# Expert stage of an encoder layer: gather ahead of the bias table's clearing, and the last expert's rows joined to resident sums by products

### Which function is being tuned?

```python
def moe(x2d, router_w, router_b, w_up, b_up, w_down, b_down):
    logits = (x2d @ router_w + router_b).astype(jnp.float32)
    top_val, top_idx = lax.top_k(logits, TOP_K)          # TOP_K = 4 of 32
    gates = jax.nn.softmax(top_val, axis=-1)
    ...
    def expert_block(args):
        xb, e = args                                     # 128 rows of one expert
        hcat = xb @ w_up[e] + b_up[e]
        return clamped_swiglu(hcat) @ w_down[e] + b_down[e]
    ...
    contrib = g_s[:, None].astype(x2d.dtype) * y_buf[dest]
    return jax.ops.segment_sum(contrib, tok_s, num_segments=M)

# in the layer:  h = h + moe(hn, ...);  then  out = rmsnorm(h, final_norm_w)
```

### Which lines change?

- Start: GpSimd clears only the gather's target; the bias table is cleared by VectorE. The stores of sums wait for the first gather. The first weight products wait for half of the turned rows instead of all, and the fourth own-bias product and the second expert's row numbers come between them.
- Last expert: its second half is turned ahead of slot 9 instead of behind it, and the gated part is taken ahead of slot 11's split. The overflow tables are computed in three parts between the splits of the last block instead of behind it.
- End: the sums of the 31 experts before are read back as soon as the 31st scatter is done. The last expert's gated rows are split into a high and a low part and multiplied with a one-hot matrix (slot by token), which puts them in token order in the eight banks; VectorE adds them to the resident sums. The last expert isn't scattered.

```diff
+        y_half = lambda tile, i: tile[:, 4 * i:4 * i + 4, :].rearrange("p k s -> p (k s)")
+
+        def pool_scatter(pool, n, B, it, par):
             pool.wait_ge(tod, 2 * n + 2)
             for k in ("D0", "D1"):
                 pool.wait_ge(B.free_sem((par, k)), B.after(it, (par, k)))
@@ -2273,10 +2281,11 @@
             pool.indirect_dma_start(out=acc_dram, out_offset=bass.IndirectOffsetOnAxis(ap=to_row[:, par:par + 1], axis=0),
                                     in_=y[:, :], in_offset=None, bounds_check=T + P - 1, oob_is_err=True,
                                     compute_op=ALU.add).then_inc(scattered, 16)
-            if not last:
+            if B is main:
                 pool.wait_ge(scattered, 16 * n + 16)
-            if not last and B is main:
                 pool.sem_inc(rows_out, 1)
+            else:
+                pool.wait_ge(scattered, 16 * n)
...
             slot_matmuls(pe, n, 8, B, it, keys, a_hi, a_lo, 0)
+            if not nxt:
+                pe.wait_ge(actd, 2 * n + 2)
+                pe_turn(pe, B, it, (par, "A1"), an, 1)
             slot_matmuls(pe, n, 9, B, it, keys, a_hi, a_lo, 2)
...
             act.sem_inc(used[3], 1)
+            if not nxt:
+                act_gated(act, B, it, par, 1)
...
-            act.wait_ge(rows_out, n + 1)
+            last = B is main and not nxt
+            if not last:
+                act.wait_ge(rows_out, n + 1)
             act.wait_ge(tod, 2 * n + 2)
             for i in range(2):
                 key = (par, f"D{i}")
                 act.wait_ge(B.fill_sem(key), B.count(it, key))
                 if i == 1:
                     act.sem_inc(used[3], 1)
-                act.activation(y[:, 512 * i:512 * i + 512], B.tile(key)[:, :], ACT.Identity, scale=gslot[:, par:par + 1])\
-                   .then_inc(B.free_sem(key), 1)
+                if last:
+                    act.activation(y_half(X_hi[1], i), B.tile(key)[:, :], ACT.Identity, scale=gslot[:, par:par + 1])\
+                       .then_inc(y_hi_done, 1)
+                else:
+                    act.activation(y[:, 512 * i:512 * i + 512], B.tile(key)[:, :], ACT.Identity, scale=gslot[:, par:par + 1])\
+                       .then_inc(B.free_sem(key), 1)
 
         def dve_block(dve, n, e, B, it, par, nxt, nxt2):
             lo = lambda *js: [split_lo(dve, n, j) for j in js]
-            lo(7, 8)
+            last = B is main and not nxt
+            lo(7)
+            if last:
+                overflow_counts(dve)
+            lo(8)
+            if last:
+                overflow_tables(dve)
             take_lo(dve, B, it, (par, "A0"), a_hi, a_lo, 0, hi_a, 2 * n + 1)
             lo(9)
+            if not nxt:
+                dve_swiglu(dve, n, B, it, par, 1, 0)
+                dve_swiglu(dve, n, B, it, par, 1, 1)
+                lo(10)
+                take_lo(dve, B, it, (par, "A1"), a_hi, a_lo, 1, hi_a, 2 * n + 2)
+                lo(11)
+                if last:
+                    overflow_ends(dve)
+                    last_rows(dve, n, B, it, par)
...
-            pool_scatter(pool, n, B, it, par, B is main and not nxt)
+            if B is main and not nxt:
+                for k in ("D0", "D1"):
+                    pool.wait_ge(B.free_sem((par, k)), B.after(it, (par, k)))
+            else:
+                pool_scatter(pool, n, B, it, par)
...
-            own_bias(3)
-            for i in range(2):
-                pe.wait_ge(pro.free_sem((0, f"X{i}")), pro.after(0, (0, f"X{i}")))
-            pe_meta(pe, 1, 1, pro, 0, (1, "M"))
             keys = [(0, "U00"), (0, "U01")]
             for j in range(4):
+                if j % 2 == 0:
+                    half = (0, f"X{j // 2}")
+                    pe.wait_ge(pro.free_sem(half), pro.after(0, half))
                 slot_matmuls(pe, 0, j, pro, 0, keys, X_hi[0], X_lo[0], 2 * j)
+                if j == 0:
+                    pe_meta(pe, 1, 1, pro, 0, (1, "M"))
+                if j == 1:
+                    own_bias(3)
             pe.wait_ge(bd_done, NT)
             biases(pe, 0, pro, 0, 0, main, 0, 0)
...
-        def overflow(dve):
+        def last_rows(dve, n, B, it, par):
+            dve.wait_ge(tokd, E)
+            dve.tensor_scalar(onehot[:, :], iota[:, 0:T], -1.0, tokf[:, 0:1], ALU.add, ALU.is_equal).then_inc(onehot_done, 1)
+            dve.wait_ge(tod, 2 * n + 2)
+            for i in range(2):
+                dve.wait_ge(y_hi_done, i + 1)
+                dve.scalar_tensor_tensor(out=y_half(X_lo[1], i), in0=B.tile((par, f"D{i}"))[:, :], scalar=gslot[:, par:par + 1],
+                                         in1=y_half(X_hi[1], i).bitcast(F32), op0=ALU.mult, op1=ALU.subtract)\
+                   .then_inc(B.free_sem((par, f"D{i}")), 1)
+
+        def overflow_counts(dve):
...
+        def overflow_tables(dve):
+            ch = Chain(dve, och, 1, 7)
...
+        def overflow_ends(dve):
+            ch = Chain(dve, och, 1, 11)
...
             dve_sel(dve, 0, 0, 0)
+            dve.memset(biasb[:, :, :], 0.0).then_inc(bias_clear, 1)
             dve_rows(dve, 0, pro, 0, (0, "M"))
...
             own_bias(1)
+            split_lo(dve, 0, 1)
             for i in range(2):
                 take_lo(dve, pro, 0, (0, f"X{i}"), X_hi[0], X_lo[0], i, hi_x, i + 1)
-            split_lo(dve, 0, 1)
+            split_lo(dve, 0, 2)
             dve_rows(dve, 1, pro, 0, (1, "M"))
-            split_lo(dve, 0, 2)
             own_bias(2)
...
-            if what == "dve":
-                overflow(eng)
...
+            sp.wait_ge(gathered, 16)
             store_sums(0, 0)
             store_sums(0, T)
             store_sums(1, P)
...
             load_block(sp, E - 1, E - 1, False)
+            ad = acc_dram[0:T, :].rearrange("(t p) d -> p t d", p=P)
+            sp.wait_ge(scattered, 16 * (E - 1))
+            for t in range(NT):
+                sp.dma_start(x[:, t, :], ad[:, t, :]).then_inc(sums_in[t], 16)
...
-            sp.wait_ge(scattered, 16 * E)
-            sp.wait_ge(overflowed, 1)
-            ad = acc_dram[0:T, :].rearrange("(t p) d -> p t d", p=P)
-            for t in range(NT):
-                sp.dma_start(x[:, t, :], ad[:, t, :]).then_inc(sums_in[t], 16)
+                    sp.wait_ge(scattered, 16 * (GROUP * i + GROUP + E - 1))
+                    for t in range(NT):
+                        sp.wait_ge(sums_in[t], 16)
+                    for t in range(NT):
+                        sp.dma_start(x[:, t, :], ad[:, t, :]).then_inc(again, 16)
...
-            pool.memset(biasb[:, :, :], 0.0).then_inc(bias_clear, 1)
             pool.memset(xg[:, :], 0.0).then_inc(cleared, 1)
...
             experts_and_overflow(pe, "pe")
+            pe.wait_ge(onehot_done, 1)
+            for k in ("D0", "D1"):
+                pe.wait_ge(main.free_sem((1, k)), main.after(PAIRS - 1, (1, k)))
+            for t in range(NT):
+                for i in range(2):
+                    out = psum[2 * t + i][:, :]
+                    pe.matmul(out, onehot[:, P * t:P * t + P], y_half(X_hi[1], i), start=True, stop=False)
+                    ins = pe.matmul(out, onehot[:, P * t:P * t + P], y_half(X_lo[1], i), start=False, stop=True)
+                ins.then_inc(joined[t], 1)
...
-                act.wait_ge(sums_in[t], 16)
+                act.wait_ge(added, t + 1)
...
             dve.wait_ge(fw_in, 16)
-            for t in range(NT):
+
+            def add_last(t):
+                dve.wait_ge(sums_in[t], 16)
+                dve.wait_ge(joined[t], 1)
+                rows = x[:, t, :].rearrange("p (b n) -> p b n", b=2)
+                dve.tensor_tensor(rows, rows, two_banks(t), ALU.add).then_inc(added, 1)
+
+            def scale(t):
                 dve.wait_ge(root[t], 1)
                 dve.reciprocal(fs[:, t:t + 1], fs[:, t:t + 1]).then_inc(scaled[t], 1)
                 dve.wait_ge(scaled[t], 1)
                 dve.scalar_tensor_tensor(out=x[:, t, :], in0=x[:, t, :], scalar=fs[:, t:t + 1], in1=keep["final_w"][:, :],
                                          op0=ALU.mult, op1=ALU.mult).then_inc(outd, 1)
+
+            for t in range(3):
+                add_last(t)
+            scale(0)
+            add_last(3)
+            for t in range(1, NT):
+                scale(t)
```

More of the change, by code:

```diff
@@ L2089, in experts @@
         brow = sb("bias_rows", [P, 512], BF16)
+        onehot = sb("token_of_slot", [P, T], F32R)
         fs = sb("final_sums", [P, NT + 1])
@@ L2128, in experts @@
         cleared = sem("x_cleared")
-        overflowed = sem("overflow_blocks_done")
+        y_hi_done = sem("last_rows_hi")
+        onehot_done = sem("token_of_slot_done")
+        joined = [sem(f"last_rows_joined{t}") for t in range(NT)]
+        again = sem("sums_in_again")
+        added = sem("last_rows_added")
+        group_over = sem("overflow_group_over")
         sums_in = [sem(f"sums_in{t}") for t in range(NT)]
@@ L2266, in pool_gather @@
```

(28 more changed lines are left out.)

### What did one profiled run look like?

One profiled execution on the slowest core, in us unless ns is written; L12 is line 12 of the kernel. 1 busy time (PEld: TensorE's weight loads), 2 busy tenths in 40 slices (PEclk: granted clock), 3 DMA queues, 4 the chain that ended last, 5 costly groups with the idle time before them and its releaser, 6 DMA issues.

```text
span 1706.5 us, 33644 instructions
## 1 busy us (share of the span) xinstructions
PE 1608.1 (94%) x12579; PEld 1322.1 (77%) x12580; DVE 1429.5 (84%) x1558; ACT 1102.8 (65%) x1076; POOL 230.3 (13%) x196
## 2 busy tenths in 40 slices
PE   7999889889795999999999999999999999999994
PEld 6778777777674888888888888888888888888883
DVE  5585677776585999999999999899999999989995
ACT  4643425333424777777877777777777777777773
POOL 0001111010101211112111111111111111111110
PEclk9999999999897999999999999999999999999997
DMA  6231101000337999999999999999999999999994
GB/s 203 75 102 56 31 16 30 10 22 15 101 121 259 363 386 373 387 383 379 382 371 380 384 380 384 374 381 380 384 374 380 379 377 382 370 385 380 381 385 132
DMA packets 207456, 470.70 MB, mean 276 GB/s; under 512 B 18718, under 2 KB 29804, under 8 KB 207276
## 3 DMA queue, kind: packets, MB, share of 16 engines
q1 hardware_dynamic: 197579, 442.22, 70.0%
q0 software_dynamic: 9216, 25.18, 6.3%
q10 hardware_dynamic: 576, 2.10, 0.3%
HBM read 453.82 MB, written 23.99 MB: 280 GB/s over the span
## 4 chain that ended last, share of the span: by engine, by line
PE 51%; DMA 7%; DVE 6%; issue 2%; ACT 1%; SPq 0%; DVEq 0%; POOL 0%; POOLq 0%; ACTq 0%
PE bank L2186 16%; PE bank L2189 16%; PE bank L2187 16%; DVE moe_w_lo L2172 5%; DMA w_raw<-in_expert_w_up 5%; PE bank L2224 3%; ACT moe_w_hi L2168 1%; DMA w_raw<-in_expert_w_down 1%; PE bank L2203 0%; DMA moe_x_gathered<-hn_rows,moe_gather_rows 0%; DMA sum_rows<-moe_y,moe_scatter_rows 0%; DMA x<-sum_rows 0%; DVE moe_a_lo L2235 0%; DVE moe_act_natural L2289 0%; DVE moe_x_lo L2235 0%
## 5 line engine op out<-in xcount | busy, mean ns | idle before, releaser
L2172 DVE TENSOR_TENSOR moe_w_lo<-w_raw,moe_w_hi 128x2048 fp32r<-128x2048 f32 x384 | 870.2, 2289 | 75.4 <-ACT moe_w_hi L2168 74.8
L2168 ACT ACTIVATE moe_w_hi<-w_raw 128x2048 fp32r<-128x2048 f32 x384 | 736.2, 1918 | 211.6 <-PE bank L2189 87.1
L2186 PE MATMUL bank<-moe_w_hi,moe_x_hi 128*128 128x512 f32 x1024 | 405.5, 396 | 0.0
L2189 PE MATMUL bank<-moe_w_lo,moe_x_hi 128*128 128x512 f32 x1024 | 400.2, 391 | 0.0
L2187 PE MATMUL bank<-moe_w_hi,moe_x_lo 128*128 128x512 f32 x1024 | 399.7, 390 | 0.0
L2189 PEld LDWEIGHTS bank<-moe_w_lo,moe_x_hi 128*128 128x128 f32 x1024 | 192.8, 188 | 40.9
L2187 PEld LDWEIGHTS bank<-moe_w_hi,moe_x_lo 128*128 128x128 f32 x1024 | 193.0, 189 | 38.4
L2186 PEld LDWEIGHTS bank<-moe_w_hi,moe_x_hi 128*128 128x128 f32 x1024 | 193.0, 188 | 38.3 <-issue 0.2
L2186 PE MATMUL bank<-moe_w_hi,moe_a_hi 128*128 128x512 f32 x512 | 203.3, 397 | 1.4 <-DVE moe_a_lo L2235 1.4
L2189 PE MATMUL bank<-moe_w_lo,moe_a_hi 128*128 128x512 f32 x512 | 199.7, 390 | 0.0
L2187 PE MATMUL bank<-moe_w_hi,moe_a_lo 128*128 128x512 f32 x512 | 199.3, 389 | 0.0
(11 more groups left out here) (341 smaller groups left out, 2015.4 us busy)
## 6 DMA issues: line engine op xcount, KB each, us to landing
w_raw<-in_expert_w_up SPq DMA_DIRECT2D x512, 512.0 KB, 9.2
w_raw<-in_expert_w_down SPq DMA_DIRECT2D x256, 512.0 KB, 9.4
proj_w_raw<-in_w_in SPq DMA_DIRECT2D x36, 384.0 KB, 3.2
mixer_bias_table<-in_att_bias SPq DMA_DIRECT2D x16, 256.0 KB, 2.7
x<-in_w_o SPq DMA_DIRECT2D x8, 512.0 KB, 7.0
sum_rows<-x SPq DMA_DIRECT2D x5, 512.0 KB, 6.7
x<-in_x ACTq DMA_DIRECT2D x4, 512.0 KB, 6.0
x<-in_x SPq DMA_DIRECT2D x4, 512.0 KB, 3.8
```

Source lines behind the costliest of these rows:

```text
L2168: act.activation(w_hi[:, j % RING, :], raw[:, j % RAW, :], ACT.Copy).then_inc(hi_w[j % RING], 1)
L2172: eng.tensor_tensor(w_lo[:, j % RING, :], raw[:, j % RAW, :], w_hi[:, j % RING, :].bitcast(F32), ALU.subtract)\
L2186: pe.matmul(out, s_hi[:, k, :], w_hi[:, j % RING, w], start=first, stop=False)
L2189: ins = pe.matmul(out, s_hi[:, k, :], w_lo[:, j % RING, w], start=False, stop=ends)
```

### How long did it take before?

| | us |
|---|---|
| median of three runs | 1712.28 (1712.21 to 1713.74) |
| profiled execution, its own time | 1708.28 |
| profiled execution, span | 1706.5 |
| TensorE busy | 1608.1 (94%) |
| VectorE busy | 1429.5 (84%) |
| ScalarE busy | 1102.8 (65%) |
| chain that ended last: TensorE / DMA / VectorE | 51% / 7% / 6% |

### What was predicted before the run?

TensorE was taken to bound the expert stage between its first products and the last expert. About 3 us at the start and 4.8 us at the end make 7.8 us: 1704.5 us, range 1700.5 to 1708.0.

### What happened to the run time?

The edit saved 0.52% of the run time.

| | before | after |
|---|---|---|
| median | 1712.28 us | 1703.38 us |
| lowest to highest of seven | 1711.18 to 1715.73 | 1700.06 to 1707.59 |
| ratio | | 0.9948, interval 0.9934 to 0.9961 |
| span of the profiled execution | 1706.5 us | 1703.4 us |
| its own time | 1708.28 us | 1705.18 us |

A forecast was written before the change was run, and what follows sets the result against it.

The forecast's parts named there:

- The end gives 4.8 us: Last block: VectorE's last pass ends at about 1697.5 instead of 1702.3 us, a gain of 4.8 us.
- turning the last expert's second half earlier: Last block: earlier turning saves only about 0.7 us, since VectorE gains some 4 us of overflow tables.
- The terms that were to take the place of scatter and read-back: End: low part of the last rows, four products per token tile, four VectorE additions; scatter (5.9 us) and read-back (5.4 us) leave.
- the branches past the overflow loop: End: about 2.1 us on ScalarE, hidden behind the scatter until now; VectorE will pay as much.
- an addition: End, on VectorE: about 1.2 us for each of four, the size of the own-bias additions.
- The start gives 3 us: First expert's start: earlier issue, quieter gather and half of the turned rows together gain about 3 us.
- Issuing the gather earlier: Start: taking a 1.8 us clearing from ahead of the first expert's gather gains 0.6 us.
- starting the products on half of the turned (transposed) rows: Start: first products begin when half of the turned rows is there, a gain of 1.2 us.
- the quieter gather: Start: with the stores of sums held back, the first expert's 6.75 us gather gains 1.5 us.
- A gain at the ends reaches the end undiminished, since TensorE waits only in the last block: Expert stage: TensorE bounds it from first products to last expert, so a gain at the ends reaches the span's end undiminished.
- The weight loads follow, since slots are split sooner: Start: the weight loads keep up with the earlier first products because slots 1 and 2 are split sooner; no size given.
- The way to 1713 us: tables in VectorE's way, loads slowed by the read-back, the start lost: Strongest opposing case: tables delay last-block splits 4 us, read-back slows last loads, later loads lose the start; slower: chance 0.05.

The follow-up runs named there:

- the end part alone: The changed kernel with its start part undone, against the kernel before: 1705.18 us, ratio 0.9962 (0.9947 to 0.9976).
- the start part alone: The kernel before with only the change's clearing, waits and order ahead of the first products, end as before: 1713.8 us, ratio 1.0003.

### Why the prediction's total held and some of its steps did not

The main cause is the end. With the last expert's scatter and the read-back behind it out of the chain, the time from the start of the 31st scatter to the end of the span fell from 46.14 to 40.70 us. In four other kernels with this end it is 40.34 to 40.71 us, in one that also loads 2.1% more bytes 40.77, and with the old end and the new start 46.92. Against the kernel before, the end part alone took 0.9962 of the time (0.9947 to 0.9976), the start part alone 1.0003 (0.9989 to 1.0016).

- *The end gives 4.8 us.* Right in kind, a little small: 5.4 us. Up to the first read of the last down products it gave 0.8 us (0.7 forecast for turning the last expert's second half earlier; no run changes that alone): TensorE's waits in this stretch add up to 1.5 us instead of 2.5. From the last down products to VectorE's last pass it gave 4.7 us (17.68 to 13.01). The terms that were to take the place of scatter and read-back came out as sized: the branches past the overflow loop take 1.9 us on VectorE (1687.08 to 1688.97; 2.1 forecast), and an addition takes 1.2 us, as forecast.
- *The start gives 3 us.* Its three terms add up to 3.3; counted from GpSimd's first clearing, the first product came only 1.74 us earlier. Issuing the gather earlier gave 0.46 us (0.6 forecast), and starting the products on half of the turned (transposed) rows 1.03 us (1.2 forecast). The mis-sized term is the quieter gather, for whose size the prediction gives no reason: it gave 0.25 us where 1.5 was forecast, 6.50 us instead of 6.75. In five executions that held the stores of sums back the gather took 6.14 to 6.69 us, in two of the old order with the stores beside it 6.75 and 7.07, so the stores were not most of its length. Holding them is worth more in the new order, though: without that wait the gather took 7.45 us, and the first product came 0.9 us later.
- *A gain at the ends reaches the end undiminished, since TensorE waits only in the last block.* This step failed. Of the 1.91 us that the stage was ahead at the first scatter, 0.43 us was left at the 31st. TensorE's waits in the trace of before are indeed only in the last block, yet the delivery of the weights, a limit of the same length, ran beside it. The trace of before shows a sign of it in another place, in what ScalarE's splits of the weights into high parts wait for. From 603 to 744 us they waited for TensorE alone (19.7 us); between 1449 and 1590 us for loads 26.0 us and for TensorE 2.6 us. What those splits waited for in the first of the two stretches (us, times):

```profile
its engine sat idle before it (us, times) until:
  PE bank L2189: 19.7, 28
  ACTq L2343: 1.6, 4
```

  and in the second:

```profile
its engine sat idle before it (us, times) until:
  DMA w_raw<-in_expert_w_up: 19.9, 22
  DMA w_raw<-in_expert_w_down: 6.1, 9
  PE bank L2189: 2.6, 4
```

  The lead of the loads over the splits was all but used up when the stage ended. After the change the pace slips from 35.2 us an expert to as much as 35.6 from about 1170 us on. When half a transfer is left out in two of each expert's four down slots (4% fewer bytes), the slip is gone (1056.43 us from the first scatter to the 31st against 1058.25), four experts' splits wait for no loads where they waited 30.9 us, and the stage is 1.2 us shorter; with 2.1% more bytes the same stretch takes 1077.13 us. Delivery holds at 380 GB/s in both of the fuller cases. That the spent lead is what makes the pace slip is argued from these runs; no wait of TensorE shows it.
- *The weight loads follow, since slots are split sooner.* They did not: the first one behind the stores was issued 11.5 us after GpSimd's first clearing instead of 8.6. That did no harm that the runs show. With the loads of two slots put ahead of the stores, the time from the first scatter to the 31st was as long, 1058.26 us.
- *The way to 1713 us: tables in VectorE's way, loads slowed by the read-back, the start lost.* The overflow tables do stand on the chain of waits in the last block, for 4.1 us of VectorE's time (1665.85 to 1667.28 and 1669.58 to 1672.25), but TensorE waited only 0.94 us for the low part behind them. ScalarE's last wait for weights, with the read-back beside it, was 1.01 us, against 1.53 before. The start was mostly lost, as said above, though not to later loads.
- *Sum 7.8 us, 1704.5 us.* The medians differ by 8.9 us and the range held, but that agreement owes something to chance: inside the stage the traces show 5.9 us. What stands ahead of the stage is unchanged, yet eight profiled executions began it between 538.4 and 545.3 us, with another granted clock ahead of it in the two that were compared. This scatter is in every median. The interval of the ratio, 6.7 to 11.3 us, begins above 5.9. The remainder goes with the clock: the seven executions of the changed kernel had a mean granted clock of 0.981, the 32 of the kernel before that ran beside the experiments 0.975. Where the clock lies between 0.978 and 0.982, nine executions of the kernel before average 1710.4 us and three of the changed kernel 1705.1, which is 5.4 us apart. They did not run side by side, and why the changed kernel had the higher clock stays open.

On delivery, the Trainium skill's page HBM Reference, section Specifications (TRN2), says that a core streaming alone measures about 425 GB/s, well above its share when both cores of a pair stream. By that, as an estimate, the loads here would have a tenth to spare, and the start's gain would have been kept. The trace differs: 380 GB/s with the scatters' additions and gathers among the loads, in the changed kernel and with more bytes alike, so here 380 decides.

The slip is not the same in every execution. The start part alone, with the early first product, had none (1056.42 us), but there half clock lasted about 2.6 us longer in the first block, and that spent most of the gain first. Its 31st scatter still started 1121.03 us after the clearing, 0.5 us sooner than in the changed kernel and 0.9 us sooner than with the two slots loaded early; with all the bytes, delivery allowed that once. And a spent lead alone is not a slip: with the stores of sums not held back, the splits waited for loads 13.8 us and for TensorE 5.8 us already in the first three experts behind the first scatter, and the stretch took 1056.56 us. What decides in which execution the pace slips is not settled.

### What carries over to other kernels?

An engine without waits isn't yet the only limit: look at what the engines that feed it wait for, early and late in a long stage, and see whether their lead grows or shrinks. That is a sign and no proof: here the splits' waits for loads showed that the lead was gone, and only a run with more bytes showed that delivery had no room (18.9 us more). A gain ahead of a long stage may be spent inside it (0.43 us of 1.91 us was left here); the one behind it counted in full, when the scatter and the read-back left the last expert's chain (5.4 us). When two traces differ ahead of the change, measure from a mark inside the changed stage.

### What was not expected of the hardware?

- From the first scatter to the 31st, 2.1% more bytes cost 18.9 us, while 4% fewer gave 1.8 us: delivery and products were level to within about 2 us in 1057.
- The granted clock in the first block rose from 0.50 to 1.00 at different points of the same opening work. The first weight product came 12.3 to 12.5 us after the clearing in the changed kernel and in the start part alone; half clock ended about 3.3 us behind it in the one and about 5.9 us in the other, which moved the first scatter by 1.3 us (63.28 to 64.61).
- The same stages ahead of the experts took 538.4 to 545.3 us in eight executions: a spread of 6.9 us, more than the whole gain of the change inside its stage (5.9 us).
